# Six modulation panels as multiply-adds on VectorE, and the first experts' gate products between their gathers

## The edit

`A_DVE = A_NAR + 2`: the panels 12 to 17 (four in the narrow stage, two in the first merge) are now summed by VectorE from ring slots 4 to 7. In the narrow stage one chunk of the panel follows the mixer slot behind each weight chunk. TensorE frees the four ring slots with four tiny products (`ring_read`) once VectorE has read them all, and turns the finished row with `mac_columns` in place of `ada_turn`. ScalarE no longer copies these rows out of PSUM. In the first merge the branch weights move from slots 0, 1, 6, 7 to slots 0 to 3, which changes what their splits, and the splits of the next gate's first two chunks, wait for. For the experts' first block, two gathers stand ahead of each of the first expert pair's gate products, instead of all eight ahead of the first.

```diff
+        A_DVE = A_NAR + 2
-        FIRST_BRANCH = {12: (2, 0, 11), 13: (2, 1, 12), 14: (2, 6, 17), 15: (2, 7, 18)}
+        FIRST_BRANCH = {12: (2, 0, 11), 13: (2, 1, 12), 14: (2, 2, 12), 15: (2, 3, 17)}
...
+            def ring_read(a):
+
+                pe.wait_ge(mac_used, 16 * (a - A_DVE + 1))
+                pe.wait_ge(ada_copied, START + A_DVE)
+                for _ in range(4):
+                    mm(PS[:, 6, 0:1], ones, ones[:, 0:1]).then_inc(ring_out, 1)
...
-                ada_panel(A_NAR + i, T_NAR + i, 4)
+                if i < 2:
+                    ada_panel(A_NAR + i, T_NAR + i, 4)
+                else:
+                    ring_read(A_NAR + i)
                 weave_mixers(5 * i + 4)
...
-                ada_panel(A_MERGE, T_MERGE + 1, 4)
+                ring_read(A_MERGE)
                 pe.wait_ge(gate_sig, 3)
                 pe.wait_ge(operand_lo, 2)
                 for j, (q0, tiles) in enumerate(BRANCHES):
-                    rows(2 * j, q0 if j == 0 else 4 + q0, q0, inputs_hi[j], inputs_lo[j], tiles,
-                         weave=lambda q: ada_turn(A_MERGE) if j == 0 and q == 0 else None)
-                    if j == 0:
-                        ada_panel(A_MERGE + 1, T_MERGE + 2, 2)
-                    if j == 1:
-                        ada_turn(A_MERGE + 1)
+                    rows(2 * j, q0, q0, inputs_hi[j], inputs_lo[j], tiles,
+                         weave=lambda q: mac_columns(A_MERGE) if j == 0 and q == 0 else None)
+                ring_read(A_MERGE + 1)
+                mac_columns(A_MERGE + 1)
...
-            for v in range(8):
-                if v % 2 == 0:
-                    pe.wait_ge(tok_split, v + 2)
-                gather(0, v if v >= 2 else None, v)
-            pe.wait_ge(acc_done, START + 8)
+            def first_gathers(q):
+
+                for v in (2 * q, 2 * q + 1):
+                    if v % 2 == 0:
+                        pe.wait_ge(tok_split, v + 2)
+                    gather(0, v if v >= 2 else None, v)
...
                         for q in range(4):
+                            if first and p == 0 and part == 0:
+                                if q < 3:
+                                    first_gathers(q + 1)
+                                pe.wait_ge(acc_done, START + 2 * q + 2)
                             w = [expert_chunk(c0 + 8 * part + 2 * q + e) for e in range(2)]
...
-            for i in range(2):
-                split(T_LATER, split_waits(i))
+            for i, free in ((0, -4), (1, -6)):
+                split(T_LATER, (0, i, free))
...
+            def mac_add_up(a, q, chunk):
+
+                used_up = a * 16 + (4 * q - 16 * A_DVE)
+                if q == 0:
+                    dve.wait_ge(mac_row, a + (START - A_DVE))
+                for k in range(4):
+                    s, acc = silu_c[:, 4 * q + k, 0:1], mac[:, k % 2]
+                    if q == 0 and k < 2:
+                        ins = dve.tensor_scalar(acc, chunk[:, k], s, None, ALU.mult)
+                    else:
+                        dve.wait_ge(mac_used, used_up + (k - 1))
+                        ins = dve.scalar_tensor_tensor(out=acc, in0=chunk[:, k], scalar=s, in1=acc, op0=ALU.mult, op1=ALU.add)
+                    ins.then_inc(mac_used, 1)
+                if q == 3:
+                    dve.wait_ge(mac_used, used_up + 4)
+                    dve.wait_ge(ada_turned, a + START)
+                    dve.tensor_tensor(arow[:, :], mac[:, 0], mac[:, 1], ALU.add).then_inc(mac_row, 1)
+
+            def mac_ring_chunk(a, q, turn):
+
+                dve.wait_ge(ring_in[4 + q], (turn + 1) * 16)
+                mac_add_up(a, q, ring[:, 4 + q])
...
                     weave_mixers(5 * i + q)
+                    if i >= 2:
+                        mac_ring_chunk(A_NAR + i, q, T_NAR + i)
...
+            mac_ring_chunk(A_MERGE, 0, T_MERGE + 1)
             early_low(42)
+            mac_ring_chunk(A_MERGE, 1, T_MERGE + 1)
             early_low(43)
+            mac_ring_chunk(A_MERGE, 2, T_MERGE + 1)
             split_operand(1, mix_lo, proj[:, 0:12, :], mix_hi)
             split_operand(2, hv_lo, hv, hv_hi)
+            mac_ring_chunk(A_MERGE, 3, T_MERGE + 1)
             split(0, 0)
             split(1, 1)
-            split(2, 6)
-            ada_add(A_MERGE)
-            split(3, 7)
+            split(2, 2)
+            mac_add(A_MERGE)
+            mac_ring_chunk(A_MERGE + 1, 0, T_MERGE + 2)
+            split(3, 3)
             merge(0, 0, T_MERGE + 2, 2)
+            mac_ring_chunk(A_MERGE + 1, 1, T_MERGE + 2)
+            mac_ring_chunk(A_MERGE + 1, 2, T_MERGE + 2)
             split(4, 0)
-            ada_add(A_MERGE + 1)
-            merge(0, 1, T_MERGE + 2, 7)
+            merge(0, 1, T_MERGE + 2, 3)
+            mac_ring_chunk(A_MERGE + 1, 3, T_MERGE + 2)
             split(5, 1)
-            merge(0, 2, T_MERGE + 2, 8)
+            merge(0, 2, T_MERGE + 2, 4)
+            mac_add(A_MERGE + 1)
```

More of the change, by code:

```diff
@@ L366, in _ @@
                 load(T_MERGE + 1, 4 + q, w_ada[4 * A_MERGE + q])
-            for q in range(2):
+            for q in range(4):
                 load(T_MERGE + 2, q, w_br[q])
             for q in range(4):
-                load(T_MERGE + 2, 2 + q, w_ada[4 * A_MERGE + 4 + q])
-            for q in range(2, 4):
-                load(T_MERGE + 2, 4 + q, w_br[q])
+                load(T_MERGE + 2, 4 + q, w_ada[4 * A_MERGE + 4 + q])
             def load_mac(at):
@@ L380, in load_mac @@
                         if a >= 2:
-                            sp.wait_ge(mac_used, 4 * (a - 1))
+                            sp.wait_ge(mac_used, 4 * (4 * (A_MAC - A_DVE) + a - 1))
                         sp.dma_start(mac_ring[a % 2].rearrange("p a n -> p (a n)"), w_ada[4 * A_MAC + a]).then_inc((mac_in0, mac_in1)[a % 2], 16)
@@ L398, in _ @@
                 if c >= 2:
-                    sp.wait_ge(mac_used, 4 * (20 + c + 1))
+                    sp.wait_ge(mac_used, 4 * (4 * (A_MAC - A_DVE) + 20 + c + 1))
                 load_expert(c, w_exp[c])
@@ L463, in ada_turn, with mac_columns @@
                 last.then_inc(ada_turned, 1)
-            def mac_columns(a, count):
-                pe.wait_ge(mac_row, START + count)
+            def ring_read(a):
[3 more added lines that the diff above has]
+                    mm(PS[:, 6, 0:1], ones, ones[:, 0:1]).then_inc(ring_out, 1)
+            def mac_columns(a):
+                pe.wait_ge(mac_row, a + (START - A_DVE + 1))
                 pe.wait_ge(ada_added, START + a)
@@ L708, in weave_mixers @@
                 if slot % 5 == 0:
-                    ada_turn(A_NAR - 1 + slot // 5)
+                    a = A_NAR - 1 + slot // 5
+                    ada_turn(a) if a < A_DVE else mac_columns(a)
                 u = slot - SCORE_SLOT
@@ L755, in weave_hyena @@
                 if slot == 0:
-                    ada_turn(A_MERGE - 1)
+                    mac_columns(A_MERGE - 1)
                 if slot in HYENA_SLOTS:
@@ L791, in weave_rows @@
                     if j == 2 and q == 1:
-                        mac_columns(n * 2 + A_MERGE, n * 2 - 1)
+                        mac_columns(n * 2 + A_MERGE)
                 for j in range(3):
@@ L801, in merge_part @@
                     rows(2 * j, 4 + q0, first + (12 + q0), inputs_hi[j], inputs_lo[j], tiles)
-                mac_columns(n * 2 + (A_MERGE + 1), n * 2)
+                mac_columns(n * 2 + (A_MERGE + 1))
             pe.wait_ge(nar_first, START + 6)
@@ L898, in scatter @@
                 last.then_inc(acc_mm, 1)
-            for v in range(8):
-                if v % 2 == 0:
-                    pe.wait_ge(tok_split, v + 2)
-                gather(0, v if v >= 2 else None, v)
-            pe.wait_ge(acc_done, START + 8)
-            pe.wait_ge(route_ready, 1)
-            nr = pe.value_load(rounds_i[0:1, 0:1], min_val=1, max_val=MAX_ROUNDS)
+            def first_gathers(q):
[3 more added lines that the diff above has]
+                    gather(0, v if v >= 2 else None, v)
             def group(it, now, first=False):
-                pe.wait_ge(acc_done, START + it * 24)
+                if first:
+                    first_gathers(0)
+                else:
+                    pe.wait_ge(acc_done, START + it * 24)
                 for p in range(2):
@@ L973, in _ @@
             group(1, 1)
+            pe.wait_ge(route_ready, 1)
+            nr = pe.value_load(rounds_i[0:1, 0:1], min_val=1, max_val=MAX_ROUNDS)
             with pe.Fori(1, nr * 2) as h:
@@ L1199, in _ @@
                 early_split(4 * i + 5)
-                ada_copy(A_NAR + i, T_NAR + i, 8)
+                if i < 2:
+                    ada_copy(A_NAR + i, T_NAR + i, 8)
                 weave_mixers(5 * i + 4)
@@ L1236, in _ @@
             split(T_MERGE, FIRST_BRANCH[13])
-            ada_copy(A_MERGE, T_MERGE + 1, 8)
             split(T_MERGE, FIRST_BRANCH[14])
             split(T_MERGE, FIRST_BRANCH[15])
-            ada_copy(A_MERGE + 1, T_MERGE + 2, 6)
```

(22 more changed lines are left out.)

## What the kernel has to compute

```python
sc = jax.nn.silu(c)
ml = [m[:, None, :] for m in jnp.split(sc @ w_ada[l] + b_ada[l], 6, axis=-1)]
hl = modulate(rmsnorm(x_lat, g_mix[l]), ml[0], ml[1])
pl = hl @ w_in[l]
...                       # attention, Hyena and RG-LRU branches from pl
x_lat = x_lat + ml[2] * merge_branches(o_att, o_hy, o_lru, gate_l, *br_p)
fl = modulate(rmsnorm(x_lat, g_ffn[l]), ml[3], ml[4]).reshape(B * N, D)
x_lat = x_lat + ml[5] * moe_ffn(fl, *moe_p).reshape(B, N, D)   # 16 experts, top 2 in the best group
return rmsnorm(x_lat, final_g)
```

## The kernel as it stood

| | |
|---|---|
| median of 3 runs | 1434.47 us (1433.22 to 1437.35) |
| profiled execution | 1436.8 us, span 1435.0 us |
| PE busy | 1352.1 us (94%) |
| DVE busy | 739.5 us (52%) |
| ACT busy | 419.6 us (29%) |
| DMA moved | 434.08 MB, mean 303 GB/s |
| split's low part, L1657, 128x2048 | 52 times, mean 2289 ns |
| modulation product, `ps<-ring,silu_c` | 576 records, mean 635 ns, in parallel on four column groups |

### Its profile

One profiled execution on the slowest core, in us unless ns is written; L12 is line 12 of the kernel. 1 busy time (PEld: TensorE's weight loads), 2 busy tenths in 40 slices (PEclk: granted clock), 3 DMA queues, 4 the chain that ended last, 5 costly groups with the idle time before them and its releaser, 6 DMA issues.

```text
span 1435.0 us, 18705 instructions
## 1 busy us (share of the span) xinstructions
PE 1352.1 (94%) x7408; PEld 920.2 (64%) x7408; DVE 739.5 (52%) x1215; ACT 419.6 (29%) x448; POOL 0.2 (0%) x4
## 2 busy tenths in 40 slices
PE   5798999999999999999999999979999999998896
PEld 1255777788887777888888899953443443443443
DVE  4554348865666647667676776461341331322224
ACT  2343248744433233424434333211001000000004
POOL 0000000000000000000000000000000000000000
PEclk9799999999999999999999999979999999999999
DMA  9988656655554368777867785609999999999994
GB/s 366 416 313 348 261 224 238 236 219 220 206 211 174 118 248 361 285 278 263 312 249 285 266 346 183 234 26 423 419 422 419 420 422 421 421 420 422 421 421 166
DMA packets 59561, 434.08 MB, mean 303 GB/s; under 512 B 6624, under 2 KB 6688, under 8 KB 7456
## 3 DMA queue, kind: packets, MB, share of 16 engines
q1 hardware_dynamic: 58176, 421.55, 74.6%
q10 hardware_dynamic: 1312, 11.50, 2.0%
HBM read 430.93 MB, written 2.10 MB: 302 GB/s over the span
## 4 chain that ended last, share of the span: by engine, by line
PE 78%; DMA 8%; DVE 8%; ACT 4%; issue 2%; ACTq 0%; SPq 0%; DVEq 0%
PE ps L439 76%; DMA ring<-w_exp 5%; DMA norm_x<-ctx_t 2%; DMA ring<-w_ada 1%; DVE ring_r L1403 1%; ACT arena_r L1217 1%; ACT arena L1140 1%; DVE kvx L1915 1%; PE ps L689 0%; PE ps L462 0%; DVE arena L1505 0%; DVE spec L1869 0%; DVE arena L1502 0%; DVE spec L1699 0%; DVE kvx L1696 0%
## 5 line engine op out<-in xcount | busy, mean ns | idle before, releaser
L439 PE MATMUL ps<-norm_x_r,ring_r 128*128 128x256 f32 x640 | 185.8, 290 | 1.0 <-ACT proj L1197 1.0
L1657 DVE TENSOR_TENSOR ring_r<-ring,arena_r 128x2048 fp32r<-128x2048 f32 x52 | 118.9, 2289 | 99.7 <-ACT arena_r L1217 85.9
L439 PE MATMUL ps<-arena_r,proj_r 128*128 128x256 f32 (+1 forms) x720 | 153.5, 316 | 5.2 <-DVE kvx L1915 5.2
L439 PE MATMUL ps<-ring_r,norm_x_r 128*128 128x512 f32 x384 | 152.0, 396 | 1.0 <-DVE proj L1555 1.0
L439 PEld LDWEIGHTS ps<-arena_r,proj_r 128*128 128x128 f32 x720 | 113.5, 192 | 33.3 <-issue 19.5
L439 PE MATMUL ps<-arena_r,norm_x_r 128*128 128x512 f32 x432 | 133.2, 389 | 0.0
L439 PEld LDWEIGHTS ps<-norm_x_r,ring_r 128*128 128x128 f32 x640 | 123.3, 193 | 4.1 <-issue 2.0
L1217 ACT ACTIVATE arena_r<-ring 128x2048 fp32r<-128x2048 f32 x42 | 80.3, 1915 | 128.9 <-PE ps L439 120.2
L439 PE MATMUL ps<-ring,norm_x 128*64 128x512 f32 x352 | 100.8, 597 | 5.7 <-DMA ring<-w_exp 4.5
L439 PEld LDWEIGHTS ps<-arena_r,norm_x_r 128*128 128x128 f32 x432 | 81.1, 188 | 16.8
L439 PE MATMUL ps<-ring,spec 128*64 128x512 f32 x328 | 89.9, 596 | 1.6 <-DMA norm_x<-w_exp 1.2
(11 more groups left out here) (317 smaller groups left out, 2379.5 us busy)
## 6 DMA issues: line engine op xcount, KB each, us to landing
ring<-w_exp SPq DMA_DIRECT2D x125, 1024.0 KB, 17.6
ring<-w_in SPq DMA_DIRECT2D x80, 1024.0 KB, 5.0
ring<-w_ada SPq DMA_DIRECT2D x72, 1024.0 KB, 9.6
norm_x<-w_exp SPq DMA_DIRECT2D x34, 1024.0 KB, 16.4
ring<-w_br SPq DMA_DIRECT2D x16, 1024.0 KB, 4.9
ring<-w_out SPq DMA_DIRECT2D x16, 1024.0 KB, 4.9
con<-w_exp SPq DMA_DIRECT2D x16, 1024.0 KB, 17.6
lru_m<-w_exp SPq DMA_DIRECT2D x16, 1024.0 KB, 18.3
```

What stands on the lines that cost most here:

```text
L439: return pe.matmul(o, l, r, start=start, stop=stop, **kw)
L1657: dve.tensor_tensor(ring_r[:, slot], ring[:, slot], w_hi[HIGH_OF[slot]], ALU.subtract).then_inc(split_lo, 1)
```

## Forecast, written ahead of the run

TensorE was taken to bound the kernel, only just, where panels leave, with VectorE becoming the narrow stage's limit. Narrow stage 10 lost, merge 6 lost, experts 8 gained: 8 us slower, 1442.5 us, range 1431 to 1451.

## Measured

Slower: a run takes 2.6% more time than it did.

The changed kernel takes 1470.34 us (median of 4 runs, 1467.47 to 1471.67) against 1433.85 us (1431.27 to 1437.35): 36.5 us slower, ratio 1.0256, 95% interval 1.0238 to 1.0275. The direction was forecast, the size was not: 1442.5 us, with a range up to 1451. The profiled execution took 1467.5 us, its span 1465.7 us.

What follows compares the result with a forecast made beforehand.

Steps and rivals of the forecast that it cites:

- VectorE becomes the limit of the narrow stage: Narrow stage: a panel leaves 7.8 us of usable VectorE idle time against 11.6 us of new work, so VectorE limits.
- the four panels lose 10 us: Narrow stage: TensorE stops behind the fourth weight chunk for VectorE; four panels lose some 10 us instead of winning 14.6.
- slot by slot sum: Narrow stage: 8.1 us of VectorE a slot, 9.5 with a short convolution, against 7.1 to 8.8 of TensorE.
- the second merge panel's saving is lost behind the fourth branch chunk: First merge: waiting 9.3 us plus the sum's 0.7, less 3.6 saved, loses 6 us.
- The first panel's 3.6 us: First merge: this panel stood beside a wait for the first branch split, so its 3.6 us return nothing.
- the experts gain 8 us: Experts: the weight stream restarts when the first gate product, begun near 951 instead of 959.61, frees a buffer; 8 us gained.
- The rival, that VectorE slips into its idle time: Half of 21.8 us returns without holding TensorE, merge loses 2, experts give 8: near 1424 us; chance of faster 0.18.

## Looking back

### Why the prediction had the direction right and the size wrong

The change costs 36.5 us (1433.85 to 1470.34). **The main cause is the narrow stage: its part costs 26.9 us**, the difference between the whole change and the kernel with these four panels back on TensorE (1443.44 us). The two panels of the first merge cost 14.1 us, measured by putting them back on TensorE as well (1429.38 us), and the first experts' gathers put between their gate products gain 4.6 us: with these alone, and all panels on TensorE, the kernel took 1429.38 us.

**That VectorE becomes the limit of the narrow stage: right.** The forecast set 7.8 us of usable idle VectorE time in a panel against 11.6 us of new work. With TensorE's stop taken away and all sums kept, the stage took 151.3 us against 142.9 before, VectorE was busy 129.2 us, waited 15.6 us for ScalarE's exponential and, but for 0.7 us at the start, never for TensorE. With half of the multiply-adds of this stage cut to an eighth of their columns as well, 14.0 us of VectorE's work, it took 139.7 us. VectorE's load alone is thus worth +8.4 us on the stage although TensorE lost four panels of 3.64 us each.

**That the four panels lose 10 us: this step failed, they lose 26.9.** The forecast named the stop, TensorE waiting behind each fourth weight chunk for all four modulation chunks, but its slot by slot sum gave hardly more than VectorE's load. Taking the stop away, with the loads waiting for VectorE themselves, gave 18.9 us back on the whole kernel (1451.49 us). It costs in two ways:

- Each engine waits for the other in turn. TensorE stood still 7.4, 5.2, 6.9 and 5.5 us, 25.0 in all. In the same stage VectorE then waited 17.0 us for scores, values and turns that TensorE had not yet done; without the stop these waits were gone.
- TensorE comes back slow. The granted clock of the stage fell from 0.99 to 0.90, and behind each stop the products ran at the lower of the two levels, 1.2 GHz in place of 2.4: two scores took 2.05 us where they take 1.02. From the first stop's end to the next modulation turn passed 11.5 us; the same work at full clock is the 7.2 us of the kernel before and 0.9 for the four release products, so 3.4 us went there, and counted in the same way 2.3, 3.0 and 2.3 us behind the other three. On TensorE's own account 25.0 us of standing still, 11.0 of slow restarts and 3.6 of release products, less the 14.6 of the four panels, make 25.0 of the 26.9 us. With twenty products that nobody reads ahead of each stop the kernel became 8.5 us faster, although it did 19 us more work, and the stage's granted clock was 0.96. The forecast ran every restart at full speed. The Trainium skill, page "TensorE: Matmul & The Clock Gate", section "Why this matters for your kernels", warns of idle gaps between bursts of products for this reason. The trace agrees at both ends: behind waits of 0.66 and 0.90 us the clock stayed at the upper level, behind 5.2 to 9.6 us it was at the lower. It was at the lower behind 2.69 us too, and behind 2.39 us it fell within 2.2 us of the restart, so of the four filled stops two were cured.

**That the second merge panel's saving is lost behind the fourth branch chunk: right, the size was short.** The forecast had 6 us lost. In the profiles the branches' stretch grew by 11.0 us. The stop itself came as predicted (9.3 us forecast, 9.6 measured, a chain of ScalarE's split, VectorE's low part, a branch merge and the last chunk: this step named the path rightly). What was missing again is the restart at half clock: releasing the slots and forming the columns took 3.4 us together, and the next chunk 7.2 us instead of 5.6. Moving the last modulation chunk ahead of the split on VectorE, which sat idle 6.2 us just before, brought 7.5 us back, and the stretch took 42.7 us where it had taken 50.1, and 39.1 before the change. So most of this loss was the order of the work and not its amount. The first panel's 3.6 us indeed returned nothing: TensorE waited 1.8 us for the first split before and 3.9 us now.

**That the experts gain 8 us: right in kind, too large.** Alone it measured 4.6 us, and 5.5 us from the first gather to the end in the profiles. The forecast took the first freed buffer for the restart of the weight stream. With the gathers put between the gate products alone, that one came 10.1 us earlier, counted from the first gather, but the next ones 7.9 and 5.6 us, since a gate step with two gathers in it frees its pair every 5.7 us instead of every 3.4. The third pair's lead, 5.6 us, is what the end gained.

**The rival, that VectorE slips into its idle time and gives half of the panels back: wrong.** In no kernel that kept all sums on VectorE was the stage as short as 142.9 us.

The sum by parts is 26.9 + 14.1 - 4.6 = 36.4 us. It closes by construction, as each part is the difference of two neighbouring kernels. Independent of it are the two profiles: between the same events the parts are 26.9, 11.0 and -5.5 us. The merge's 14.1 and 11.0 differ, and the cause of these 3 us is open; in the profiles of the two kernels whose times give the 14.1, the experts' part, the same code, took 487.0 and 483.9 us. The rest of the profiles' difference of 30.8 us is 0.5 us in the gates, 2.5 us in the router's products, at a lower granted clock for a reason that stays open, and -4.6 us ahead of the first moved panel, which is scatter.

### What to carry to other kernels

Before work is moved off a busy engine, add up the receiver's in-order load over one period of the loop, its waits for a third engine included: with 24 us busy and 5 us of such waits in 37 us, there was no room for 11.6 more. A wait of the leading engine for the whole of the helper's work, placed where it only hands on a buffer, can cost more than the helper's load, here 18.9 us against 8.4: let the load into the buffer wait for the last reader instead. Price a stop of TensorE as the idle time plus the restart at half clock, 2.3 to 3.4 us each in the narrow stage here, and look on the receiving engine for idle time just ahead of the awaited piece (7.5 us for a move of one line).

### What the runs showed of the hardware

- TensorE's clock: after waits of 5.2 to 9.6 us it always came back at the lower level, after 0.66 and 0.90 us it stayed at the upper. In between the profiles give no single answer: after 2.69 us it was at the lower at once, after 2.39 us it was first at the upper and at the lower 2.2 us later. The wait of 2.97 to 2.99 us ahead of the narrow stage's third panel, the same code in all kernels, was followed by two products in 1.19 to 1.30 us in three profiles and in 2.04 or 2.05 us in five; in all eight the turn behind them was at half speed (1.06 us). The four release products of one column took 1.05 us behind waits up to 2.39 us and 1.87 us behind longer ones.
- A multiply-add of 128x512 float32 on VectorE takes 0.75 us by itself and four in a row 2.73 us, from the ring slots as from the other buffers. The addition of two such rows took 0.69 us. The Trainium skill, page "VectorE: DVE Perf Modes", section "The TRN2 errata — SBUF-src ops pay a fixed extra latency per instruction", gives 691 ns for this addition, and 2291 ns for one of 2048; the trace agrees (691 to 693 ns, and 2289 ns for the splits).
